# Streamed products of a two-layer trunk: plain float32 matmuls on the landed tiles instead of float32r high and low parts

## The chip, the cores and the metric

One core of a Trainium2 chip runs the whole kernel in one launch. The metric is the device time of one execution in microseconds (us), the median of several executions. The profile's span, from the first to the last instruction, is shorter than that time by what lies before and after.

## What is computed

A decoder trunk of two layers on 272 tokens (16 meta tokens and 256 of the sequence) with 1024 features, everything in float32. In each layer the normed tokens go through one wide input product, whose columns feed three mixers; the gated mixer outputs are summed and go through an output product. Layer 0 ends with a dense SwiGLU (hidden size 2816), layer 1 with a top-2-of-8 choice of SwiGLU experts (hidden size 3584).

```python
for layer in range(DEPTH):                      # DEPTH = 2
    u = rmsnorm(h, attn_norm[layer])
    (...) = jnp.split(u @ w_in[layer], offsets, axis=-1)
    o_mla = mla_branch(...)                     # attention, 8 heads
    o_gla = gla_branch(...)                     # chunked linear attention, 4 heads
    o_hgrn = hgrn2_branch(...)                  # the same with other gates
    gates = jax.nn.sigmoid(gate_logits).reshape(B, L, N_BRANCH, D_MODEL)
    mixed = (gates[:, :, 0] * (o_mla @ w_mla_o[layer])
             + gates[:, :, 1] * (o_gla @ w_gla_o[layer])
             + gates[:, :, 2] * (o_hgrn @ w_hgrn_o[layer]))
    h = h + mixed @ w_out[layer]
    u = rmsnorm(h, ffn_norm[layer])
    if layer % 2 == 0:
        h = h + swiglu(u, w_ff_gate[i], w_ff_up[i], w_ff_down[i])
    else:
        h = h + moe_swiglu(u, w_router[i], b_router[i], w_exp_gate[i], w_exp_up[i], w_exp_down[i])
```

## The kernel before

Activations lie transposed in SBUF: features on the 128 partitions, tokens along the free axis, so a tensor of 1024 features is 8 slices of 128 x 272. The weights of the layers are cut into jobs (`layer_jobs`, `ff_jobs`), each with one weight tile of 512 KB (128 x 1024): 8 blocks of 128 x 128, contracted one after another into one PSUM bank (for `wo`, the mixers' output weights, 4 blocks for each of two banks; for `fd`, the down product, three tiles of 8, 8 and 6 blocks fill one bank). A block against the tokens is a product: 128 x 128 weights, 272 columns, or 256 in those jobs of layer 1 whose meta tokens nobody asks for (`live`). There are 220 jobs.

The five instruction queues each run the list of jobs `g` in order. SyncE (SP) loads tile `g` into the landing tile `raw[g % RAW]`, waiting for job `g - RAW` to have been multiplied; RAW is 6. ScalarE (ACT) copies the landed tile to `hi` in the type float32r, two to three jobs ahead (`split_hi`, L721 to L728; LOOK = 3). VectorE (DVE) takes `raw - hi` as `lo` (`split_lo`, L1033 to L1040), written over the landed tile. The moving operands are split in the same way: the normed tokens U (`norm`, UH L758 and UL L1052), the gated mixer outputs (OH and OL, L1204 to L1206, and for attention the steps `ot`, L882 and L1283), the mixture (UH L821, UL L1180), the feed-forward's input (XH L741, XL L1162) and hidden values (HH L1155, HL L1157). TensorE (PE) waits for both parts and makes each product of three matmuls, float32r by float32r (`product`, L1589 to L1594):

```python
MM(ps, h, xh_, start=first, stop=False)
MM(ps, h, xl_, start=False, stop=False)
return MM(ps, l, xh_, start=False, stop=last)
```

The jobs alternate between two PSUM banks. A job's result is taken out by ACT or DVE (`evacuate`, `finish`), and a new job waits until the bank of the job before last is free (`drained`).

Between the halves of the jobs stand the steps of the mixers: `build_schedule` puts each step (`mla_steps`, `la_steps`) at a half job, and ACT's and DVE's parts of it up to two halves later (LATE). Their matmuls are plain float32 (for example L1668, the attention's queries: `wuq` block by latent slice, 2 for each of 8 heads and 2 layers; L1708, probabilities by values; L1771, chunk products). GpSimd (POOL) adds squares for the norms and one of the gated terms.

A norm needs all 8 slices of the residual hT: squares on ACT (L736), sums over partitions by a matmul with ones (L1582, L1587), a root on ACT (Ln L747, Exp L749; ahead of it a table load, L960 issued by `preload_act_table_set`), the scaling on DVE (L1047), and then the splits. The first product of the layer waits for slice 0 (`u_ready`).

After the last mixer output weight, SP starts loading expert chunks of 1 MB (14 buffers). The experts' loop (L1907 gate and up, L1924 down) uses plain float32 matmuls with 32-column stationary blocks, four side by side in the array's column groups; it runs once per expert with up to 96 tokens, here 8 times 42 chunks.

Of the kernel before, what the change touches and what calls it, by code (L numbers as in the profile page):

```python
# [18 lines left out]
F32, F32R, I32 = mybir.dt.float32, mybir.dt.float32r, mybir.dt.int32  # L19
# [4 lines left out]
P = 128  # L24
D = 1024
KD = D // P
META = 16
# [25 lines left out]
RAW, HI, LOOK, LOOK_LO = 6, 4, 3, 2  # L53
# [157 lines left out]
def mla_steps(layer):  # L211
    out = [("ss", 0), ("vm", 0)]
    for h in range(0, HEADS, 2):
        for s in ("qk", "nrm", "sc", "rc", "pt"):
            out += [(s, h), (s, h + 1)]
        out += [("pv", h + 1)]
    return [(layer, s, i) for s, i in out + [("ot", t) for t in range(4)]]
# [27 lines left out]
def build_schedule():  # L245
# [4 lines left out]
    for layer in range(DEPTH):  # L250
# [9 lines left out]
        heads = [s for s in mla if s[1] != "ot"]  # L260
# [6 lines left out]
        for s in mla[len(heads):]:  # L267
            side.setdefault(end + s[2] // 2, []).append(s)
# [15 lines left out]
def bass_hybrid_trunk(nc, A, out):  # L284
# [7 lines left out]
    for layer, kind, i in jobs:  # L292
        n = 2 if kind == "wo" else 1
        j = dict(part=parts, parts=n, out=outputs, exp=nexp, silu=nsilu, gate=ngate)
        parts += n
        outputs += n if kind != "fd" else int(i % 3 == 2)
        nexp += kind in ("q", "r", "hg")
        ngate += kind == "gate"
        nsilu += kind in ("q", "r", "hg", "fu")
        of_job.append(j)  # L300
# [11 lines left out]
    ACT_PART = {"ss", "vm", "qk", "nrm", "sc", "rc", "pt", "ot", "gz", "pre", "scan", "mul1", "mul2", "vt", "kt",  # L312
                "o"}
    DVE_PART = {"ss", "qk", "ks", "nrm", "sc", "rc", "pt", "pv", "ot", "gz", "scan", "mul1", "mul2", "mul3", "kt",
# [3 lines left out]
    MLA_NAMES = {"ss", "vm", "qk", "ks", "nrm", "sc", "rc", "pt", "pv", "ot"}  # L318
# [22 lines left out]
    with ExitStack() as ctx:  # L341
# [33 lines left out]
        landing = ExitStack()  # L375
# [10 lines left out]
        OH = sb("OH", [P, 4, T], F32R, tok)  # L386
        OL = sb("OL", [P, 4, T], F32R, tok)
# [37 lines left out]
        HH = sb("HH", [P, NF, T], F32R, dense)  # L425
        HL = sb("HL", [P, NF, T], F32R, dense)
        XH = sb("XH", [P, KD, T], F32R, dense)
        XL = sb("XL", [P, KD, T], F32R, dense)
# [25 lines left out]
        late = sb("late", [P, 2924])  # L454
# [22 lines left out]
        hi_made, lo_made = sem("hi_made"), sem("lo_made")  # L477
# [4 lines left out]
        mix_done, mixed_hi = sem("mix_done"), sem("mixed_hi")  # L482
        x_hi, x_ready = sem("x_hi"), sem("x_ready")
# [11 lines left out]
        u_whole, u_hi, u_split = sem("u_whole"), sem("u_hi"), sem("u_split")  # L495
# [56 lines left out]
        def squares_of_act(phase, m):  # L552
# [3 lines left out]
        need_u = {g: n for n, g in enumerate(g for g, (_, k, i) in enumerate(jobs)  # L556
                                             if i == 0 and k in ("dq", "wout"))}
        whole_before = {0: 0, 2: 1, 3: 2}
# [157 lines left out]
        def _(act):  # L716
# [3 lines left out]
            def split_hi(g):  # L720

                layer, kind, i = jobs[g]
                n = tile_source(layer, kind, i)[1]
                n = n[0] * n[1]
                act.wait_ge(landed[g % RAW], 16 * (g // RAW + 1))
                if g >= HI:
                    act.wait_ge(stream_done, of_job[g - HI]["part"] + of_job[g - HI]["parts"])
                A_(hi[g % HI][:, 0:n], raw[g % RAW][:, 0:n], ACT.Copy).then_inc(hi_made, 1)  # L728

# [8 lines left out]
            def raw_hi(m):  # L738

                drained(act, norm_after[1] + m)  # L740
                A_(XH[:, m, :], hT[:, m, :], ACT.Copy,  # L741
                   scale=par[:, 0, PCOL["ffn"] + m:PCOL["ffn"] + m + 1]).then_inc(x_hi, 1)
# [8 lines left out]
            def norm(phase):  # L751
# [4 lines left out]
                for k in range(KD):  # L756
                    act.wait_ge(u_whole, KD * whole_before[phase] + k + 1)
                    A_(UH[:, k, :], mixed[:, k, :], ACT.Copy).then_inc(u_hi, 1)  # L758

# [11 lines left out]
            def evacuate(g):  # L771
# [23 lines left out]
                elif kind == "fg":  # L795
                    x = ez[:, j["silu"] % 2, c]
# [16 lines left out]

            def mixture_hi(g):

                layer, kind, i = jobs[g]
                if kind == "wo" and ORDER[i // 4] == 2:
                    for m in (2 * i, 2 * i + 1):
                        act.wait_ge(mix_done, mixed_by(layer, 0, m))
                        c = live(layer, kind)  # L820
                        A_(UH[:, m, c], mixed[:, m, c], ACT.Copy).then_inc(mixed_hi, 1)  # L821

            def mla(layer, name, i):
# [54 lines left out]
                elif name == "ot":  # L878

                    act.wait_ge(mla_dve, N(layer, "pv", 2 * i + 1, "dve"))  # L880
                    act.wait_ge(stream_done, J(layer, "wo", 11)["part"] + 2)
                    A_(OH[:, i, asks(layer):], OT[:, i, asks(layer):], ACT.Copy).then_inc(mla_act, 1)  # L882
# [60 lines left out]
            split_hi(0)  # L943
            norm(0)
            for g in range(1, LOOK):
                split_hi(g)
# [4 lines left out]
            for g in range(NG):  # L951
                if g + LOOK < NG:
                    split_hi(g + LOOK)
                if g in norm_before:
                    if g in ff_start:
                        square(phase, KD - 1)
                        raw_hi(KD - 1)
# [5 lines left out]
                for half in range(2):  # L963
                    if half == 0 and g:
                        mixture_hi(g - 1)
                    if half == 0 and g in squares_at:
                        square(*squares_at[g])
                        if squares_at[g][0] == 1:
                            raw_hi(squares_at[g][1])
# [58 lines left out]
        def _(dve):  # L1028
# [4 lines left out]
            def split_lo(g):  # L1033

                layer, kind, i = jobs[g]
                n = tile_source(layer, kind, i)[1]
                n = n[0] * n[1]
                dve.wait_ge(hi_made, g + 1)
                TT(lo[g % RAW][:, 0:n], raw[g % RAW][:, 0:n], hi[g % HI][:, 0:n].bitcast(F32),  # L1039
                   ALU.subtract).then_inc(lo_made, 1)  # L1040
# [35 lines left out]
            def evacuate(g):  # L1076
# [57 lines left out]
                elif kind in ("wout", "fd"):  # L1134
# [3 lines left out]
                    if kind == "wout" and layer == DEPTH - 1:  # L1138

                        drained(dve, o)  # L1140
                        TS(mixed[:, m, c], hT[:, m, c], gains[-1][:, m:m + 1], None, ALU.mult).then_inc(u_whole, 1)
                elif kind == "fg":
# [3 lines left out]
                    if i >= 2:  # L1146
                        dve.wait_ge(silu_done, j["silu"] - 1)
                    TT(ez[:, j["silu"] % 2, :], ps, rr[:], ALU.mult).then_inc(free, 1)
# [883 lines left out]
```

## Time and profile before

| what | value |
|---|---|
| median of 3 runs | 1753.08 us (1751.44 to 1755.46) |
| span of the profiled execution | 1735.9 us |
| median less span | 17.2 us |
| PE busy | 1694.7 us, 98% of the span |
| PE weight loads | 1414.8 us, 81% |
| DVE busy | 676.6 us, 39% |
| ACT busy | 579.9 us, 33% |
| POOL busy | 123.7 us, 7% |
| chain that ended last, by engine | PE 87%, ACT 5%, DVE 3%, DMA 2% |
| mean granted TensorE clock | 0.994 |
| HBM read | 476.65 MB, 279 GB/s over the span |

The profiled execution's own time is its span and what lies around it; the runs' times are of other executions of the same kernel. Busy is the time in which an engine has at least one instruction under way. Matmuls are pipelined: one matmul's duration runs from its start to its modelled end, and the next starts before that end. So neither durations nor busy times are a price; the distance from start to start is. PEld is the loading of stationary blocks, which runs beside the matmuls. A line stands for a place in the code, x for the number of records.

### The profile page before, as it was taken

Reading aid. Unit: us, or ns where it says so; the run is one execution under the profiler, and the core shown is the slowest. Engines: PE = TensorE matmul, PEld = TensorE weight load, DVE = VectorE, ACT = ScalarE, POOL = GpSimd, SP = SyncE. Lnnn points to the kernel's source line nnn. Section 1 sums busy time; section 2 is a strip of 40 time slices with the busy share of each in tenths; the row PEclk is TensorE's granted clock in tenths of the full one; section 3 lists DMA queues with packets and bytes.
Section 4 is the critical chain, followed back from the end, with each engine's and each line's share of the span. In section 5 each row is a group of like instructions: output and inputs, shape, how many; then the busy total and the mean of one; then the engine's idle time right before and its main releaser. Section 6 shows DMA issues by size and latency. Waiting matters only on the chain.

```text
span 1735.9 us, 50787 instructions
## 1 busy us (share of the span) xinstructions
PE 1694.7 (98%) x22518; PEld 1414.8 (81%) x22518; DVE 676.6 (39%) x1309; ACT 579.9 (33%) x1190; POOL 123.7 (7%) x126
## 2 busy tenths in 40 slices
PE   8999999999998999999999999999999999999997
PEld 7999989999997999998877777777777777777754
DVE  7768687776646768777201010010100101001010
ACT  6778776543345777885300000000000000000000
POOL 0000001100010000002120201102011020110200
PEclk9999999999999999999999999999999999999999
DMA  6434334455454434335999999999999999999994
GB/s 227 134 98 134 122 110 146 158 178 175 161 176 162 137 120 135 126 130 167 419 413 419 401 419 408 411 419 402 418 409 411 419 401 415 403 403 416 386 418 192
DMA packets 89903, 485.98 MB, mean 280 GB/s; under 512 B 12684, under 2 KB 15660, under 8 KB 46416
## 3 DMA queue, kind: packets, MB, share of 16 engines
q1 hardware_dynamic: 83936, 476.12, 70.5%
q0 software_dynamic: 5616, 6.57, 1.6%
q8 instruction: 179, 2.93, 0.7%
q14 instruction: 28, 0.23, 0.0%
q10 hardware_dynamic: 144, 0.13, 0.0%
HBM read 476.65 MB, written 7.40 MB: 279 GB/s over the span
## 4 chain that ended last, share of the span: by engine, by line
PE 87%; ACT 5%; DVE 3%; DMA 2%; issue 1%; SPq 0%; POOLq 0%; POOL 0%; ACTq 0%; DVEq 0%
PE bank L1907 32%; PE bank L1924 17%; PE bank L1592 11%; PE bank L1594 10%; PE bank L1593 10%; DMA chunk<-in_w_exp 2%; ACT hi L728 1%; PE bank L1668 1%; PE bank L1708 1%; PE bank L1771 1%; PE bank L1787 1%; ACT ez L765 0%; DVE lo L1039 0%; DVE S L1346 0%; PE bank L1760 0%
## 5 line engine op out<-in xcount | busy, mean ns | idle before, releaser
L1907 PE MATMUL bank<-chunk,xt 128*32 128x256 f32 x10752 | 582.4, 379 | 1.8 <-DMA chunk<-in_w_exp 0.9
L1907 PEld LDWEIGHTS bank<-chunk,xt 128*32 128x32 f32 x10752 | 419.8, 110 | 162.5 <-DMA chunk<-in_w_exp 1.9
L1592 PE MATMUL bank<-UH,hi 128*128 128x272 f32 (+1 forms) x1024 | 309.4, 302 | 8.9 <-DVE UL L1052 5.6
L1594 PE MATMUL bank<-UH,lo 128*128 128x272 f32 (+1 forms) x1024 | 295.3, 288 | 0.0
L1593 PE MATMUL bank<-UL,hi 128*128 128x272 f32 (+1 forms) x1024 | 294.2, 287 | 0.0
L1924 PE MATMUL bank<-chunk,turned_hs 128*32 128x256 f32 x5376 | 291.7, 379 | 0.0
L1541 DVE TENSOR_TENSOR hs<-sg,bank 128x512 f32<-128x512 f32 x24 | 16.5, 688 | 693.5 <-PE bank L1907 693.5
L1039 DVE TENSOR_TENSOR lo<-raw,hi 128x1024 fp32r<-128x1024 f32 (+1 forms) x220 | 265.7, 1213 | 42.2 <-ACT hi L728 41.8
L1924 PEld LDWEIGHTS bank<-chunk,turned_hs 128*32 128x32 f32 x5376 | 208.3, 110 | 81.7
L728 ACT ACTIVATE hi<-raw 128x1024 fp32r<-128x1024 f32 (+1 forms) x220 | 229.5, 1044 | 107.1 <-PE bank L1594 105.5
L1592 PEld LDWEIGHTS bank<-UH,hi 128*128 128x128 f32 x1024 | 194.5, 190 | 19.5 <-issue 15.7
L1017 ACT ACTIVATE sg<-bank 128x512 f32<-128x512 f32 (+1 forms) x32 | 19.0, 595 | 553.0 <-PE bank L1907 553.0
L1593 PEld LDWEIGHTS bank<-UL,hi 128*128 128x128 f32 x1024 | 195.2, 191 | 0.3
L1594 PEld LDWEIGHTS bank<-UH,lo 128*128 128x128 f32 x1024 | 194.6, 190 | 0.0
L1024 ACT ACTIVATE ysb<-bank,pairs 128x256 f32<-128x256 f32 x24 | 9.6, 471 | 283.7 <-PE bank L1924 283.7
L1592 PE MATMUL bank<-XH,hi 128*128 128x272 f32 x352 | 102.3, 291 | 0.0
L1594 PE MATMUL bank<-XH,lo 128*128 128x272 f32 x352 | 102.0, 290 | 0.0
L1593 PE MATMUL bank<-XL,hi 128*128 128x272 f32 x352 | 101.5, 288 | 0.0
L695 POOL DMA_INDIRECT y_rows<-ysb,pairs x21 | 33.5, 1596 | 546.0 <-ACT ysb L1024 541.8
L1593 PEld LDWEIGHTS bank<-XL,hi 128*128 128x128 f32 x352 | 66.5, 189 | 0.0
L1592 PEld LDWEIGHTS bank<-XH,hi 128*128 128x128 f32 x352 | 66.4, 189 | 0.0
L1594 PEld LDWEIGHTS bank<-XH,lo 128*128 128x128 f32 x352 | 66.3, 188 | 0.0
(335 smaller groups left out, 1775.2 us busy)
## 6 DMA issues: line engine op xcount, KB each, us to landing
chunk<-in_w_exp SPq DMA_DIRECT2D x336, 1024.0 KB, 23.5
raw<-in_w_dense SPq DMA_DIRECT2D x212, 512.0 KB, 3.3
raw<-in_w_dense SPq DMA_DIRECT2D x8, 384.0 KB, 3.2
wuq<-in_w_uq SPq DMA_DIRECT2D x2, 1024.0 KB, 8.4
hT<-in_tokens SPq DMA_DIRECT2D x4, 272.0 KB, 3.5
wukv<-in_w_ukv SPq DMA_DIRECT2D x2, 512.0 KB, 9.0
y_rows<-acc SPq DMA_DIRECT2D x1, 1024.0 KB, 18.7
u_rows<-u_strips SPq DMA_DIRECT2D x1, 1024.0 KB, 19.2
```

Source lines behind the costliest of these rows:

```text
L695: pool.indirect_dma_start(y_rows[:], bass.IndirectOffsetOnAxis(rows[:, t, 0:1], 0), ysb[:, t, :], None, compute_op=ALU.add).then_inc(y_add ...
L728: A_(hi[g % HI][:, 0:n], raw[g % RAW][:, 0:n], ACT.Copy).then_inc(hi_made, 1)
L1017: A_(sg[p0:P, 0:2 * DQ], bank[0][0:n, 0:2 * DQ], ACT.Silu)
L1039: TT(lo[g % RAW][:, 0:n], raw[g % RAW][:, 0:n], hi[g % HI][:, 0:n].bitcast(F32), ALU.subtract).then_inc(lo_made, 1)
L1592: MM(ps, h, xh_, start=first, stop=False)
L1593: MM(ps, h, xl_, start=False, stop=False)
L1594: return MM(ps, l, xh_, start=False, stop=last)
L1668: ins = MM(Ma[:, 0:T], wuq[:, t, i * P:(i + 1) * P], dqT[:, t, :], start=t == 0, stop=t == 1)
L1708: ins = MM(bank[2][VDIM * q:VDIM * q + VDIM, lo_:T], vtok[:, b, c], keys[:, q, w_], start=b == 0, stop=b == 2)
L1771: ins = MM(L[:, n * P:(n + 1) * P], KE[a:b, t, c], QE[a:b, t, c], start=True, stop=True)
L1907: ins = MM(bank[b_ + t // 2][q * ROWS:(q + 1) * ROWS, t % 2 * DQ:(t % 2 + 1) * DQ], xt[:, t, kt0 + r, :], w_[:, (r * NQ + q) * DQ:(r * NQ ...
L1924: ins = MM(bank[4 + t // 2][q * ROWS:(q + 1) * ROWS, t % 2 * DQ:(t % 2 + 1) * DQ], turned_hs[:, at:at + ROWS], w_[:, (r * NQ + q) * DQ:(r ...
```

## The change

The high and low parts are gone. `product` is one plain float32 matmul on the landed tile, with plain float32 moving operands: U (written by the norm's scaling), `mixed` itself for the output product, OG and OT for the mixers' outputs, XF and H in the feed-forward. `split_hi`, `split_lo`, `raw_lo`, `mixture_hi`, the steps `ot` and their semaphores are removed. The memory goes to ten landing tiles instead of six; the buffer `late`, which keeps the experts' chunks above what the layers still use, shrinks to 748 columns. The order of jobs and side steps is the same. The first product of `wout` waits per slice for the mixture, the first of `fd` for the last hidden slice, and the router's logits read U.

```diff
-RAW, HI, LOOK, LOOK_LO = 6, 4, 3, 2
+RAW = 10
...
-        heads = [s for s in mla if s[1] != "ot"]
+        heads = mla
...
-        raw = [sb(f"raw{i}", [P, 1024], c=landing) for i in range(RAW)]
-        landing.close()
-
-        lo = [sb(f"lo{i}", [P, 1024], F32R, mix) for i in range(RAW)]
-        hi = [sb(f"hi{i}", [P, 1024], F32R, mix) for i in range(HI)]
-        UH = sb("UH", [P, KD, T], F32R, mix)
-        UL = sb("UL", [P, KD, T], F32R, mix)
+        raw = [sb(f"raw{i}", [P, 1024], c=mix) for i in range(RAW)]
+        U = sb("U", [P, KD, T], c=mix)
...
             def norm(phase, gain):

                 dve.wait_ge(norm_r, phase + 1)
-                for k in range(KD + 2):
-                    if k < KD:
-                        STT(mixed[:, k, :], hT[:, k, :], gain[:, k:k + 1], rr[:], ALU.mult, ALU.mult).then_inc(u_whole, 1)
-                    if k >= 2:
-
-                        m = k - 2
-                        dve.wait_ge(u_hi, KD * whole_before[phase] + m + 1)
-                        TT(UL[:, m, :], mixed[:, m, :], UH[:, m, :].bitcast(F32), ALU.subtract).then_inc(u_ready, 1)
+                for k in range(KD):
+                    STT(U[:, k, :], hT[:, k, :], gain[:, k:k + 1], rr[:], ALU.mult, ALU.mult).then_inc(u_ready, 1)
...
                 elif kind == "fu":
                     dve.wait_ge(stream_done, j["part"] + 1)
                     st.wait()
-                    x = ez[:, j["silu"] % 2, :]
-                    TT(x, x, ps, ALU.mult).then_inc(free, 1)
-                    drained(dve, o)
-                    st(CP(HH[:, i, :], x))
-                    st.wait()
-                    TT(HL[:, i, :], x, HH[:, i, :].bitcast(F32), ALU.subtract).then_inc(silu_done, 1)
+                    TT(H[:, i, :], ez[:, i % 2, :], ps, ALU.mult).then_inc(free, 1)
...
-            def product(ps, g, k, row, xh_, xl_, first, last, c0=0):
-
-                h, l = hi[g % HI][:, c0:c0 + P], lo[g % RAW][:, c0:c0 + P]
-                MM(ps, h, xh_, start=first, stop=False)
-                MM(ps, h, xl_, start=False, stop=False)
-                return MM(ps, l, xh_, start=False, stop=last)
+            def product(ps, g, x, first, last, c0):
+
+                return MM(ps, raw[g % RAW][:, c0:c0 + P], x, start=first, stop=last)
...
                 if half == 0:
-                    pe.wait_ge(hi_made, g + 1)
-                    pe.wait_ge(lo_made, g + 1)
+                    pe.wait_ge(landed[g % RAW], 16 * (g // RAW + 1))
...
-                            pe.wait_ge(mla_dve, N(layer, "ot", k, "dve"))
-                        ins = product(bank[oo % 2][:, c], g, k, k, OH[:, k, c], OL[:, k, c], k == 0, k == 3,
-                                      k * 256 + half * P)
+                            pe.wait_ge(mla_dve, N(layer, "pv", 2 * k + 1, "dve"))
+                        x = (OG if i >= 4 else OT)[:, k, c]
+                        ins = product(bank[oo % 2][:, c], g, x, k == 0, k == 3, k * 256 + half * P)
...
+                    elif kind == "wout":
+                        if i == 0:
+                            pe.wait_ge(mix_done, mixed_by(layer, 0, k))
+                        x = mixed[:, k, c]
```

## Rows read from the trace of the kernel before

**Rows 1.** The page: busy time, share of the span, instructions of each engine

```profile
PE 1694.7 (98%) x22518; PEld 1414.8 (81%) x22518; DVE 676.6 (39%) x1309; ACT 579.9 (33%) x1190; POOL 123.7 (7%) x126
```

**Rows 2.** Busy times by stage; last: granted clock, DMA share, GB/s

```profile
core 0: us, PE busy (x) PEld busy (x) DVE busy (x) ACT busy (x) POOL busy (x), PEclk, DMA share, GB/s
...
12.41:18.55 6.14, 5.63 (x25) 4.70 (x25) 5.72 (x15) 4.05 (x7) 0.00 (x0) 0.72 1.02 420
18.55:531.80 513.25, 505.11 (x3937) 487.80 (x3938) 355.18 (x661) 306.24 (x604) 21.90 (x20) 1.00 0.44 145
531.80:545.00 13.20, 7.87 (x38) 6.89 (x37) 9.68 (x23) 7.84 (x16) 0.00 (x0) 0.74 0.44 175
...
852.53:1724.65 872.12, 870.98 (x16128) 628.16 (x16128) 69.54 (x120) 36.22 (x85) 83.44 (x84) 1.00 1.00 404
```

**Rows 3.** Groups by line and shape: busy us, mean ns of one, idle before

```profile
L1592 PE MATMUL bank<-UH,hi 128*128 128x256 f32 x320 | 94.7, 296 | 0.8 <-DVE O L1129 0.6 <-DVE UL L1180 0.3
...
L1592 PE MATMUL bank<-OH,hi 128*128 128x256 f32 x96 | 27.9, 291 | 2.4 <-DVE OL L1206 1.5 <-DVE O L1129 0.9
...
L1039 DVE TENSOR_TENSOR lo<-raw,hi 128x1024 fp32r<-128x1024 f32 (+1 forms) x220 | 265.7, 1213 | 42.2 <-ACT hi L728 41.8
```

**Rows 4.** PE's timeline, feed-forward and last output product: start us, duration us

```profile
340.03 0.29 PE L1592 MATMUL bank<-XH,hi 128*128 128x272 f32 x1
...
341.93 0.29 PE L1592 MATMUL bank<-XH,hi 128*128 128x272 f32 x1
...
815.87 0.28 PE L1592 MATMUL bank<-UH,hi 128*128 128x256 f32 x1
...
821.20 0.28 PE L1592 MATMUL bank<-UH,hi 128*128 128x256 f32 x1
```

**Rows 5.** Line 1668 alone (min/median/max ns), and PE's timeline at one head

```profile
L1668 PEld LDWEIGHTS bank<-dqT,wuq x64: 187/189/193, 42.7 to 743.8; 128*128 128x128 f32 x64
L1668 PE MATMUL bank<-dqT,wuq x64: 390/392/396, 42.9 to 744.0; 128*128 128x272 f32 x64
...
42.87 1.08 PE L1668 MATMUL bank<-dqT,wuq 128*128 128x272 f32 x4
43.78 0.62 PE L1670 MATMUL bank<-dqT,wukv 128*128 128x272 f32 x2
```

**Rows 6.** The chain of work that ended last, one expert: start us, us, what

```profile
852.53 72.73 PE bank L1907 x1344
```

**Rows 7.** PE's waits up to 840 us: us in total, times, longest

```profile
PE bank L1592 <- DVE UL L1052: 5.6, 2, 2.8
PE bank L1708 <- ACT ptf L877: 4.0, 4, 1.0
PE bank L1771 <- DVE S L1346: 3.2, 4, 1.4
PE bank L1592 <- DVE OL L1206: 2.9, 2, 1.5
PE bank L1592 <- DVE O L1129: 2.7, 6, 0.6
PE bank L1587 <- ACT gt L736: 2.5, 1, 2.5
...
PE bank L1592 <- DVE HL L1157: 1.4, 1, 1.4
```

**Rows 8.** Timelines at the two norm starts: start us, us, what, idle before

```profile
9.44 1.23 DVE L1039 TENSOR_TENSOR lo<-raw,hi 128x1024 fp32r<-128x1024 f32 x1 [1.48 <-ACT hi L728]
10.59 1.32 DVE L1047 SCALAR_TENSOR_TENSOR mixed<-hT,par,rr 128x272 f32<-128x272 f32 x3
...
12.41 0.36 PE L1592 MATMUL bank<-UH,hi 128*128 128x272 f32 x1 [2.74 <-DVE UL L1052]
...
533.10 1.28 ACT L960 ACT_TABLE_LOAD   x1
...
536.63 1.33 DVE L1047 SCALAR_TENSOR_TENSOR mixed<-hT,par,rr 128x272 f32<-128x272 f32 x3 [3.08 <-ACT rr L749]
...
538.45 0.57 PE L1592 MATMUL bank<-UH,hi 128*128 128x272 f32 x1 [2.85 <-DVE UL L1052]
```

More of the change, by code:

```diff
@@ L17 @@
 from concourse import mybir
-F32, F32R, I32 = mybir.dt.float32, mybir.dt.float32r, mybir.dt.int32
+F32, I32 = mybir.dt.float32, mybir.dt.int32
 ALU = mybir.AluOpType
@@ L216, in mla_steps @@
         out += [("pv", h + 1)]
-    return [(layer, s, i) for s, i in out + [("ot", t) for t in range(4)]]
+    return [(layer, s, i) for s, i in out]
 def la_steps(layer, unit):
@@ L718, in _ @@
             A_ = nc.scalar.activation
[L720 to L728, printed above, removed]
             def square(phase, m):
@@ L736, in square, with feed @@
                 A_(gt[:, m, :], hT[:, m, :], ACT.Square).then_inc(norm_sq, 1)
-            def raw_hi(m):
+            def feed(m):
                 drained(act, norm_after[1] + m)
-                A_(XH[:, m, :], hT[:, m, :], ACT.Copy,
-                   scale=par[:, 0, PCOL["ffn"] + m:PCOL["ffn"] + m + 1]).then_inc(x_hi, 1)
+                A_(XF[:, m, :], hT[:, m, :], ACT.Copy,
+                   scale=par[:, 0, PCOL["ffn"] + m:PCOL["ffn"] + m + 1]).then_inc(x_ready, 1)
             def root(phase):
@@ L812, in evacuate @@
                     sigmoid(gate_of(b, m)[:, c], ps, gate_made, (free, o // 2 + 1))
[L814 to L821, printed above, removed]
             def mla(layer, name, i):
@@ L877, in mla @@
                     A_(ptf[:, p, :], Mb[:, 0:384], ACT.Copy).then_inc(mla_act, 1)
[L878 to L882, printed above, removed]
             def la(unit, name, i):
@@ L956, in _ @@
                         square(phase, KD - 1)
-                        raw_hi(KD - 1)
+                        feed(KD - 1)
                         root(phase)
@@ L968, in _ @@
                         if squares_at[g][0] == 1:
-                            raw_hi(squares_at[g][1])
+                            feed(squares_at[g][1])
                     if half == 1:
@@ L1171, in finish @@
                 if kind == "fg":
-                    x = ez[:, j["silu"] % 2, :]
+                    x = ez[:, i % 2, :]
                     dve.wait_ge(fg_silu, i + 1)
                     st(TT(x, x, rr[:], ALU.mult))
-                if kind == "wout" and layer == 0 and i < KD - 1:
-                    raw_lo(i)
-                if kind == "wo" and ORDER[i // 4] == 2:
-                    for m in (2 * i, 2 * i + 1):
-                        dve.wait_ge(mixed_hi, KD * layer + m + 1)
-                        TT(UL[:, m, c], mixed[:, m, c], UH[:, m, c].bitcast(F32), ALU.subtract).then_inc(u_ready, 1)
                 if kind == "f":
@@ L1394, in _ @@
             norm(0, gains[0])
-            for g in range(1, LOOK_LO):
-                split_lo(g)
             l0, l1 = (par[:, l, PCOL["lb"]:PCOL["lb"] + 4] for l in range(2))
@@ L1624, in stream @@
                 if kind == "fd" and i == 0 and half == 0:
[L1625 removed]
+                    drained(pe, J(layer, "fu", NF - 1)["out"])
                 for k in range(*((0, 4) if half == 0 else (4, n))):
@@ L1632, in stream @@
                             pe.wait_ge(x_ready, k + 1)
-                        xx = XH[:, k, :], XL[:, k, :]
+                        x = XF[:, k, :]
+                    elif kind == "wout":
+                        if i == 0:
+                            pe.wait_ge(mix_done, mixed_by(layer, 0, k))
+                        x = mixed[:, k, c]
                     else:
                         if g in need_u:
-                            pe.wait_ge(u_ready, 8 * need_u[g] + k + 1)
-                        xx = UH[:, k, c], UL[:, k, c]
-                    ins = product(bank[o % 2][:, c], g, k, k, *xx, first and k == 0, last and k == n - 1, k * P)
+                            pe.wait_ge(u_ready, KD * need_u[g] + k + 1)
+                        x = U[:, k, c]
+                    ins = product(bank[o % 2][:, c], g, x, first and k == 0, last and k == n - 1, k * P)
                 if half == 1:
```

91 lines of the change are left out of this document (23 added, 68 removed).

## The prediction

> **What bounds the kernel now.** I read the page's busy line first: TensorE (PE) is busy 98% of the span [rows 1], so the question is what its time is made of. The busy times by stage [rows 2] show two stages. Up to 837 us the layers stream; in the longest stretch there PE is busy 505 of 513 us, DVE 355, ACT 306, and the DMA engines 44%: PE is the bound, the vector engines are near but not at theirs, the weights come easily. From 852.53 to 1724.65 the experts run, PE busy throughout, DMA share 1.00. The change leaves the experts' code alone. What matters is the price of one 128x128 product in the layers, and how much of PE's time there is waiting.
>
> **How many products.** By the code a layer has 64 tiles of 8 products and 12 of 8 (4 by 2 halves), 608 in all, and the feed-forward 44x8 + 8x22 = 528: 2x608 + 528 = 1744. The rows count 320 + 96 = 416 of them with 256 columns (layer 1) [rows 3], so 1328 have 272.
>
> **The price before.** A product is three float32r matmuls. In the timeline five products start between 340.03 and 341.93: 0.380 us each at 272 columns; fifteen between 815.87 and 821.20: 0.355 at 256 [rows 4]. 1328x0.380 + 416x0.355 = 652 us of the 825 us from 12.41 to 837.5.
>
> **The price after.** Plain float32 matmuls are there already, in the attention's steps. The trap is in the record: its mean is 392 ns for one, which looks close to the 290 ns of a float32r one, but these are latencies, and matmuls overlap. Two things decide. First the count: line 1668 is executed 2 layers x 8 heads x 2 = 32 times and has 64 records [rows 5]; the float32r lines have one record per call. So a plain product is two records. Second the pitch: four such records start at 42.87 and the next group at 43.78, 0.91 us, so 0.229 a record, each with its own 128-column weight load [rows 5]. A plain product is 2x0.229 = 0.458 us at 272 columns. The experts check it: 1344 records, that is 672 products that go four side by side, 168 full widths, in 72.73 us: 0.432 each at 256 columns [rows 6]; times 272/256 that is 0.459. So: 1328x(0.458-0.380) = +104, 416x(0.432-0.355) = +32, together **+136 us**. All of it is on the path, since PE is the bound and each product stands in PE's queue.
>
> Each of the two records takes twice the 272 columns at the full clock (544 / 2.4 GHz = 227 ns), so the product streams its columns four times, against three times before. Priced by that alone, a fourth pass would cost what a float32r matmul does, 0.127 us at 272 and 0.118 at 256 columns [rows 4]: 0.507 a product, and 1328x0.127 + 416x0.118 = +217 for the change. The pitch of whole records, 0.458 a product, is measured on the same engine and tile shape, so I take +136 and keep +217 as a rival. The Trainium skill (FP8 and Floating Point Precision, TensorE Precision Notes) says that true FP32 is four passes through the array; by it alone, at the price of a float32r pass, the sum would be +217, and the trace agrees with the count but not with that price.
>
> **What it takes away on DVE and ACT.** All 220 tile splits go (DVE's subtractions alone are 265.7 us [rows 3], ACT's Copies stand ahead of them), and the splits of U, the gated outputs, the mixture and the hidden values. None of it is on the path except where PE waits. Nothing takes its place: the landed tile is read directly, and PE's wait is now for the DMA. A tile of 524 KB every 8x0.458 = 3.7 us asks 142 GB/s, a third of the 420 that the DMA reaches [rows 2], and less than before at 3.0 us a tile. Cost nothing: the cover is nine tiles of lead, 33 us of PE's work; were it gone, PE would wait for each landing. On SP's queue the ten tiles mean that the last layer's final loads no longer wait for its second output tile, so the experts' chunks start about two tiles sooner. Their loop is paced by PE from its first item, so I take nothing for it (up to 2 us of gain).
>
> **PE's waits, term by term** [rows 7], each wait some 0.15 us longer than listed, as a matmul's modelled end overlaps the next start:
> - The two norm starts. At the first, the product waits for a tile's split on DVE (9.44), then product, copy, subtraction of U: 10.59 to 12.41 [rows 8]. Now one DVE operation of about 0.5 lies between: U is there at about 11.1 at the latest, and up to 0.7 earlier as the split goes from ahead of it: -1.8. At the second, the table load (533.10, 1.28) stands behind a split copy on ACT that waited for the last tiles; now ACT has nothing else there and loads it under the matmuls: -1.9. From the first scaled tile (536.63) to the product (538.45) 1.8 us become 0.5: -1.3. Together **-5**.
> - Behind each start eight products took twice their time: 12.41 to 18.55 is 6.1 us against 8x0.380 = 3.0, because of three operations a tile and a granted clock of 0.72 there, 0.74 in the second [rows 2]. One DVE operation a tile (0.44, [rows 8]) is just faster than a product (0.458), so that part goes. Whether the clock still falls to the half, after a shorter idle time, no row shows: if it does, I keep 1.7 of 3 us at each start. Between -2.2 and -5.6; I take **-4**.
> - The first product behind the last gate (OL, 2.9 in 2) and the feed-forward's down start (HL, 1.4): two of three DVE operations in line go, and PE's queue ahead is longer: **-4** of 4.3 + 0.45, between -2 and -4.7.
> - Output tiles waiting for a bank (O, 2.7 in 6): per tile of 8x0.380 = 3.0 us DVE had a split of 1.2 [rows 3] and six operations of about 0.44, 3.8 us in all; now four of them, 1.8 us per 3.7. **-4**, with the small ones; at least -2.
> - The waits of the attention and state steps (ptf 4.0, S 3.2, and smaller ones; with overlaps about 11 us): a chain of ACT, DVE and PE, in which a step queues behind a split (1.2 us on DVE, [rows 3], and a Copy of the same tile on ACT). Splits gone, slots 20% longer (0.458 to 0.380): I take **-10**; none at least, 11 at most.
>
> Sum: +136 - 27 = +109. The profile's span is 1735.9 and the median of the runs 1753.1, so 17.2 us lie around the span and stay. 1753.1 + 109 = **1862 us**. Over the bounds the waits give back 11 to 30, the price per product is good to 3 ns (5 us): 1850 to 1881.
>
> **Rivals.**
> 1. The side steps' waits are latency, not load: PE still reaches them too early and they stay. For it: the four ptf waits come to 1.0 us each, alike in both layers. Against it: splits sit right in the chain. Time 1872 to 1877.
> 2. The fourth pass at full price: in a long stream a plain product costs four float32r matmuls, 0.507. For it: only fours and pairs of full-width plain records exist in the trace. Against it: their pitch, and the experts' rows, which have 0.432 for thousands. 1753 + 217 - 27 = 1943.
> 3. The other side: the two records of a line are an artefact of the record, and a product costs one, 0.229. Then -1328x0.151 - 416x0.139 = -258, the waits stay, as the slots shrink: 1495. It decides at the product: the change stops being slower where the mean product costs less than 0.374 + 27/1744 = 0.390 us. Against it: the 32 calls took 64 pitches of PE's time, and the experts' products show the same doubling [rows 6]; their span would fit no other count.
> 4. The layers are held elsewhere (a semaphore or the landing), so the product's price is hidden: no change, 1753. PE's 505 of 513 us speak against it.
>
> **Numbers.** Forecast 0.80, rival 1 0.14, rival 2 0.03, rival 3 0.02, rival 4 0.01. The range 1850 to 1881 holds the first two, with their bounds. 0.2%, 3.5 us, is about what a measurement of this kernel can tell from no change; faster 0.02, within it 0.01, slower 0.97.
>
> **What would show it.** In the profile after: one product line with 2x1744 = 3488 records, 229 ns apart at 272 columns; DVE and ACT busy about 300 us less and 250 less; PE's waits on UL, OL, HL gone and on ptf and S near zero; the second norm's table load over before its last square is due; the experts' 872 us unchanged, starting about 109 us later. A pitch other than 229 would make the forecast wrong at once; waits left at ptf would make rival 1 right.

## The result and the profile after

The changed kernel takes **1865.24 us** (1863.37 to 1866.42, 4 runs) beside 1752.26 for the kernel before: ratio 1.0636, interval 1.0619 to 1.0653, that is 113 us slower. 1862 was forecast, with 1850 to 1881 as the range.

The page of the changed kernel: busy times, the chain that ended last by engine, and the costliest groups.

```profile
PE 1838.8 (99%) x20774; PEld 1494.6 (80%) x20774; DVE 386.5 (21%) x965; ACT 356.6 (19%) x930; POOL 113.3 (6%) x126
...
PE 97%; DVE 1%; issue 1%; DMA 0%; SPq 0%; ACT 0%; POOLq 0%; POOL 0%; DVEq 0%; ACTq 0%
...
L1810 PEld LDWEIGHTS bank<-chunk,xt 128*32 128x32 f32 x10752 | 468.5, 110 | 129.4 <-issue 18.9
L1494 PE MATMUL bank<-U,raw 128*128 128x272 f32 (+1 forms) x1792 | 432.1, 393 | 2.7 <-DVE U L989 1.7
...
L1494 PE MATMUL bank<-XF,raw 128*128 128x272 f32 x704 | 161.7, 392 | 0.0
...
L1494 PE MATMUL bank<-H,raw 128*128 128x272 f32 x352 | 80.9, 393 | 0.6 <-DVE H L1087 0.6
```

DVE is busy 290 us less and ACT 223 us less than before [rows 1], and the chain that ended last was 87% PE and is 97% PE: the relief can have bought no more than PE's waits, which follow below. All products now stand at one line, 1494: 1792 + 704 + 352 records shown, with the mixers' and output products 3488 in all, twice 1744. The price can be read from the page alone: the feed-forward's gate and up products (XF) have 704 records in 161.7 us of PE without a gap, 0.230 a record and 0.459 us a product.

The same stages as [rows 2] (us of the stage, then busy PE, PEld, DVE, ACT, POOL; granted clock; DMA share; GB/s):

```profile
core 0: us, PE busy (x) PEld busy (x) DVE busy (x) ACT busy (x) POOL busy (x), PEclk, DMA share, GB/s
...
16.00:527.00 511.00, 510.92 (x2449) 418.92 (x2448) 159.36 (x417) 160.90 (x438) 10.65 (x14) 1.00 0.36 128
...
613.00:618.00 5.00, 5.00 (x16) 3.80 (x16) 4.67 (x13) 0.00 (x0) 0.00 (x0) 0.67 1.02 415
...
965.62:1852.50 886.88, 881.95 (x16128) 701.91 (x16128) 69.55 (x120) 36.23 (x85) 83.56 (x84) 1.00 0.98 392
```

In the long stretch PE is idle for 0.1 us of 511 (8 of 513 before), with DVE and ACT busy a third of the time. And PE's waits up to 970 us, which answer to [rows 7] (total, times, longest):

```profile
PE bank L1494 <- DVE U L989: 1.7, 1, 1.7
...
PE bank L1494 <- DMA C<-in_consts: 1.0, 1, 1.0
...
PE bank L1494 <- DVE H L1087: 0.6, 1, 0.6
PE bank L1490 <- ACT gt L712: 0.5, 1, 0.5
PE bank L1674 <- DVE S L1256: 0.5, 1, 0.5
```

ptf, OL, O, Q and the mixture's UL are gone; the norm starts' UL, 5.6 in two, became U, 1.7 in one; HL 1.4 became H 0.6, S 3.2 became 0.5, gt 2.5 became 0.5. One wait is new, for the constants' landing before the first product. The second norm's start, to be laid beside [rows 8]:

```profile
600.24 1.28 ACT L914 ACT_TABLE_LOAD   x1
609.88 0.43 ACT L712 ACTIVATE gt<-hT 128x272 f32<-128x272 f32 x1 [8.35 <-DVE hT L1074]
...
612.11 2.98 DVE L989 SCALAR_TENSOR_TENSOR U<-hT,par,rr 128x272 f32<-128x272 f32 x7 [2.26 <-ACT rr L725]
...
612.75 1.53 PE L1494 MATMUL bank<-U,raw 128*128 128x272 f32 x3 [1.67 <-DVE U L989]
```

The table load lies 8 us ahead of the square, as it no longer stands behind a tile's copy, and the first product starts 0.64 us after the scaling does, not 1.82.

Where the time went, by the starts of matmuls in the two traces:

| from, to | before | after | difference |
|---|---|---|---|
| start, first product | 12.4 us | 10.7 us | -1.7 |
| first product, end of the last layer's products | 825.1 | 938.0 | +112.9 |
| router and gather, up to the experts' loop | 15.0 | 16.9 | +1.9 |
| loop, first to last matmul | 871.6 | 886.4 | +14.8 |

Of the second row, the feed-forward's 528 products took 201.6 us before and 243.6 after, 42.0 more, with 0.7 less of waiting (first XH or XF product to the last HH or H product). The first three rows make +113.1, which is the whole difference of the medians. The last row makes the spans differ by 128 us (1735.9, 1863.9), and no step of the prediction has it. So that came first.

### The profile page after: what moved, and what is told of

Its sections match the earlier page's. It is cut to its first block, busy times and chain, and to the rows that moved or that the text cites. A ratio compares the mean times of both kernels' runs of the same rounds, so it can differ in the third digit from the quotient of the medians.

```text
span 1863.9 us, 46420 instructions
## 1 busy us (share of the span) xinstructions
PE 1838.8 (99%) x20774; PEld 1494.6 (80%) x20774; DVE 386.5 (21%) x965; ACT 356.6 (19%) x930; POOL 113.3 (6%) x126
## 4 chain that ended last, share of the span: by engine, by line
PE 97%; DVE 1%; issue 1%; DMA 0%; SPq 0%; ACT 0%; POOLq 0%; POOL 0%; DVEq 0%; ACTq 0%
PE bank L1494 43%; PE bank L1810 32%; PE bank L1827 16%; PE bank L1571 1%; PE bank L1611 1%; PE bank L1663 1%; PE bank L1690 1%; PE bank L1674 0%; PE bank L1589 0%; PE bank L1685 0%; PE bank L1784 0%; DMA C<-in_consts 0%; PE bank L1581 0%; PE bank L1641 0%; PE bank L1559 0%
## 5 line engine op out<-in xcount | busy, mean ns | idle before, releaser
L1810 PEld LDWEIGHTS bank<-chunk,xt 128*32 128x32 f32 x10752 | 468.5, 110 | 129.4 <-issue 18.9
L1494 PE MATMUL bank<-U,raw 128*128 128x272 f32 (+1 forms) x1792 | 432.1, 393 | 2.7 <-DVE U L989 1.7
L1494 PEld LDWEIGHTS bank<-U,raw 128*128 128x128 f32 x1792 | 332.7, 191 | 66.4 <-issue 7.6
L1494 PE MATMUL bank<-XF,raw 128*128 128x272 f32 x704 | 161.7, 392 | 0.0
L1494 PEld LDWEIGHTS bank<-XF,raw 128*128 128x128 f32 x704 | 133.8, 190 | 27.6
L1494 PE MATMUL bank<-H,raw 128*128 128x272 f32 x352 | 80.9, 393 | 0.6 <-DVE H L1087 0.6
L1494 PEld LDWEIGHTS bank<-H,raw 128*128 128x128 f32 x352 | 66.8, 190 | 14.7 <-issue 1.0
L1494 PE MATMUL bank<-OG,raw 128*128 128x272 f32 (+1 forms) x256 | 60.7, 387 | 0.0
L1494 PE MATMUL bank<-mixed,raw 128*128 128x272 f32 (+1 forms) x256 | 58.3, 387 | 0.0
L1494 PEld LDWEIGHTS bank<-mixed,raw 128*128 128x128 f32 x256 | 48.3, 190 | 8.1
```

The source lines that it names most:

```text
L1494: return MM(ps, raw[g % RAW][:, c0:c0 + P], x, start=first, stop=last)
L1810: ins = MM(bank[b_ + t // 2][q * ROWS:(q + 1) * ROWS, t % 2 * DQ:(t % 2 + 1) * DQ], xt[:, t, kt0 + r, :], w_[:, (r * NQ + q) * DQ:(r * NQ ...
```

## The experiments

### The experts' loop: 872 or 886 us

`before_again` is the kernel before, unchanged.

> The kernel before, once more, to find why its profiled span (1735.9 us) lies 17 us under its runs while the changed kernel's lies 1.7 under. Theory A, the experts' loop has a fast and a slower way to run and the first profile caught the fast one: spans of these runs are near 1750.6 us, and the profile shows the loop at about 886 us instead of 872, with short stops of PE that nothing in the program explains (as the changed kernel has them). Theory B, something outside the span takes 15 us more in the kernel before: spans near 1736 again, times 1752.

1752.82 us (1751.23 to 1757.42), ratio 1.0003 (0.9991 to 1.0016). The profiled run took 1751.23 us, its span is 1749.5: 1.7 us lie around a span, not 17. The stage of the loop, and its weight loads in the page's groups:

```profile
852.51:1738.00 885.49, 881.25 (x16128) 746.34 (x16128) 69.54 (x120) 36.20 (x85) 83.45 (x84) 1.00 0.99 399
```

```profile
L1907 PEld LDWEIGHTS bank<-chunk,xt 128*32 128x32 f32 x10752 | 497.6, 110 | 99.1 <-issue 18.5
```

The loop starts where it did (852.51 and 852.53) and takes 885 us. `after_again` is the changed kernel, unchanged:

> The changed kernel once more. Theory A of the run before: its experts' loop takes 886 us or, where this run is lucky, 872 with a span near 1849; the layers end within 1 us of where they did (945 us). Theory C, the change itself slows the loop: 886 again, and the kernel before stays at 872.

1865.83 us, span 1864.1, loop from 966.06 to 1852.3 us: 886 again. So theory A holds: the loop takes 885 to 887 us in these profiles of both kernels, and the first profile of before had caught an execution whose own time must have been near 1737.6 us (1735.9 + 1.7, an estimate), below every timed run. The change has no part in it. What differs inside is small stops of PE for which nothing in the program is late ("issue"). In `before_again`, `after` and `after_again` 22 or 23 of PE's starts in the loop lie over 0.45 us apart, which is 11 to 12 us beyond the usual pitch; in the first profile it is 2, 1.6 us. They come once per expert, from the second on about 32 us in; in `before_again` those of the second expert fall together with GpSimd's three row gathers (line 687, 992.9 to 996.5 us). In the first profile the same gathers stop nothing. Why an execution has one or the other was not tried.

### Six landing tiles

`after_raw6` changes one number.

```diff
-RAW = 10
+RAW = 6
```

> The changed kernel with 6 landing tiles instead of 10. My theory: the tiles never bound, a tile is used every 3.7 us and lands in about 3.2; the layers are unchanged, the expert chunks start two tiles (7 us) later, and PE's loop does not need them sooner: within 2 us of the changed kernel, 1865. Rival, the lead matters: PE waits on landings in the layers or the loop starts short of chunks, over 1870.

1863.57 us (1862.33 to 1866.9), ratio to before 1.0627 (1.0601 to 1.0653): the changed kernel's time. First to last product takes 936.3 us (938.0 with ten). The ten tiles are worth nothing that these runs show.

### The price of a product by itself

`before_ff_plain` is the kernel before with the feed-forward jobs in a set whose tiles are not split and whose products are one matmul; XH and HH become float32 and XL, HL go.

```diff
+    PLAIN = {g for g, (layer, kind, i) in enumerate(jobs) if kind in ("fg", "fu", "fd")}
...
             def product(ps, g, k, row, xh_, xl_, first, last, c0=0):
+                if g in PLAIN:
+                    return MM(ps, raw[g % RAW][:, c0:c0 + P], xh_, start=first, stop=last)
```

> The kernel before with the feed-forward's 528 products alone plain (its tiles and operands are not split there). There PE hardly waits, so this shows the price of a product by itself: 528x(0.458-0.380) = +41 us, less 1 us for the shorter start of the down product: 1793. Rival, the pitch of plain matmuls in a long stream is not that of the fours read before (a fourth pass at 0.127): +67, 1819.

1797.48 us (1796.01 to 1798.89), ratio 1.0254 (1.0234 to 1.0273), +45.9 us. First to last product grew from 825.1 (825.2 in the run above) to 867.8 us, +42.6 for 528 products: 0.081 each, where 0.078 was read off, and 0.127 was the rival. The time is 4.5 us over the forecast of 1793. In its profile a further 3.3 us is one stop of PE at the loop's entry ("issue"), where none of the changed products stands; what makes it was not tried. The price stands, 3 ns a product above the one read off.

### Load or pace: what made PE wait before

The prediction gave the vanished waits to the splits. But two things changed for them at once: ACT and DVE have less to do, and PE comes 20% later to each step. Two kernels take them apart. `after_splits` is the changed kernel with both passes over each tile done again, for nothing, at their old places. It also goes back to six landing tiles, so its neighbour is `after_raw6`. The splits of the moving operands (U, the gated outputs, the mixture, the hidden values) stay away:

```diff
+            def split_hi(g):
+                r, c = tile_source(*jobs[g])[1]
+                act.wait_ge(landed[g % RAW], 16 * (g // RAW + 1))
+                if g >= HI:
+                    act.wait_ge(stream_done, of_job[g - HI]["part"] + of_job[g - HI]["parts"])
+                A_(part[g % HI][:, 0:r * c], raw[g % RAW][:, 0:r * c], ACT.Copy).then_inc(hi_made, 1)
...
+            def split_lo(g):
+                r, c = tile_source(*jobs[g])[1]
+                dve.wait_ge(hi_made, g + 1)
+                x = part[g % HI][:, 0:r * c]
+                TT(x, raw[g % RAW][:, 0:r * c], x, ALU.subtract).then_inc(lo_made, 1)
...
+                    pe.wait_ge(lo_made, g + 1)
```

> The changed kernel with the tiles' two splitting passes given back (a Copy on ACT and a subtraction on DVE for each of the 220 tiles, at their old places, PE waiting for them; their results unused) and 6 landing tiles. Theory load: the waits of the attention and state steps and of the output tiles came from these passes, so 8 to 15 us come back: 1873 to 1880. Theory pace: the slower product (0.458 for 0.380 us) alone gives ACT and DVE the time they lacked: under 4 us come back, 1865 to 1869. Neither moves the 229 ns pitch of PE's records.

1868.53 us (1867.21 to 1869.52), ratio 1.0647 (1.0624 to 1.0671): 3.3 us above the changed kernel and 5.0 above `after_raw6`. PE's waits:

```profile
PE bank L1515 <- ACT gt L721: 2.5, 1, 2.5
PE bank L1519 <- DVE U L1009: 1.7, 1, 1.7
...
PE bank L1700 <- DVE S L1276: 0.5, 1, 0.5
```

At the slow pace the tiles' passes cost in one place above all: the second norm's table load stands behind a copy again, and the wait for the last square is back at its 2.5 us. In that longer idle time the granted clock fell and stayed at its lower level (1.2 GHz) for 6.8 us; in `after_raw6` it did not fall at this place. First to last product takes 4.8 us more than there (941.1 to 936.3): 2.5 of it ahead of the second norm's first product, 1.9 in the eight products behind it. Neither ptf nor O returns.

`after_pace` keeps all splits away and takes the pace back, by giving most products fewer columns. Its results are incomplete by intent, and it has one execution, the profiled one:

```diff
+                of_wo = jobs[g][1] == "wo"
+                if c0 >= (256 if of_wo else P):
+                    wide = x.shape[-1]
+                    n = {(False, 272): 219, (False, 256): 205, (True, 272): 209, (True, 256): 195}[of_wo, wide]
+                    ps, x = ps[:, 0:n], x[:, 0:n]
```

> The changed kernel (no splitting pass anywhere) at the old kernel's pace: only the first product of each job, or of each half of an output job, has all columns, the others 195 to 219 of them, so that a product costs 0.380 us on average at 272 columns and 0.355 at 256 as before (the last tokens' sums are left incomplete, so the choice of experts, and with it the experts' loop, may differ: only the layers are compared). Theory pace: PE's waits on ptf, S, Q and V come back, 6 us or more of the 9 us before; its first product to the last output product takes 808 to 815 us. Theory load: they stay near zero, under 1.5 us, and the stage takes 796 to 803 us (825 before, 938 in the changed kernel).

First to last product takes 807.9 us, just under the 808 to 815 of theory pace and well over the 803 of theory load. The waits say why:

```profile
PE bank L1679 <- DVE S L1256: 3.2, 4, 1.4
PE bank L1499 <- DVE U L989: 1.7, 1, 1.7
...
PE bank L1655 <- ACT V L878: 0.4, 2, 0.2
```

The wait for S, 3.2 us in four, is exactly that of before [rows 7]: a chain of DVE that PE reaches too early with the splits and without them. Of the two changes only pace cures it. ptf (4.0 before), O and Q are gone here too, so of the side steps' waits 3.6 us are there, where theory pace had 6 or more and theory load under 1.5: each theory is right for a part. Taking the splits away is enough to make ptf, O and Q vanish (`after_pace`); with the slower pace they stay away even when the tiles' passes are back (`after_splits`). Whether the slower pace would also cover the splits of the moving operands no run shows. The 825.1 us of before split like this: without any split, at the same pace, 807.9, which is 17 us that the splits made, as load or as steps of a chain (the narrower matmuls are by their columns some 2 us longer than meant, so rather 19); with the pace of plain products 938.0, which is 130 more where the products cost 136 by the prediction's prices. What is left as gain by pace is an estimate of 4 to 6 us.

`after_splits_table` has the two unused passes and the table load ahead of the copy that waits:

```diff
+                if g in norm_before and g not in ff_start:
+                    act.preload_act_table_set("natural_log_exp_and_others")
+                    norm(phase)
                 if g + LOOK < NG:
                     split_hi(g + LOOK)
```

> The changed kernel with the two unused splitting passes given back, as before (1868.5 us), but in layer 1 the table load and the norm's steps on ACT ahead of the tile's copy, which waits for the last feed-forward job. Theory: the 3 us that the passes cost at this pace all come from that one place (PE's wait for the last square is 2.5 us there, 0.5 in the changed kernel): 1865 to 1866, and that wait back at 0.5. Rival, the load costs at many places a little: 1868.

1862.80 us (1859.99 to 1864.71), ratio 1.0616 (1.0596 to 1.0636), and the wait for the square is 0.5 us again, as in the changed kernel:

```profile
PE bank L1515 <- ACT gt L721: 0.5, 1, 0.5
```

That is 5.7 us under `after_splits`, where 2.5 to 3.5 had been forecast (1865 to 1866), and within a microsecond of `after_raw6`. The granted clock doesn't fall at the second start here, and the eight products behind it take 3.7 us, not 5.7; the forecast had left that out. By the page DVE is busy for 631.9 us here and ACT for 566.1, 455 us more than in the changed kernel (386.5 and 356.6): nearly the whole cost of that work, at the slow pace, was the place of a table load and of the norm's steps in ACT's queue.

### Undoing the start alone

`before_plain_start` keeps float32r everywhere but in the first two jobs of each layer (PLAIN as above with `kind == "dq"`). The norm scales all eight slices before it splits any, and in layer 1 ACT has the table load and the norm's steps ahead of the copy that waits for the last tile, as in the run above:

```diff
-                for k in range(KD + 2):
+                for k in range(2 * KD):
...
-                    if k >= 2:
+                    if k >= KD:
...
-                        m = k - 2
+                        m = k - KD
...
+                if g in norm_before and g not in ff_start:
+                    act.preload_act_table_set("natural_log_exp_and_others")
+                    norm(phase)
+                    phase += 1
```

> The kernel before with the first two jobs of each layer (32 products) plain on the scaled tokens, the splits of U made behind the scaling, and the second norm's table load ahead of the wait for the last tile. Cost 32x0.078 = 2.5 us. Gain: at the first start the third job begins at about 18.3 instead of 21.6 us, at the second start 1 to 4.4 us earlier, by whether the clock falls to the half there: 1745 to 1748. Rival: the later splits of U make the third job wait (DVE needs 8x0.44 + 8x0.37 = 6.5 us for both, PE 7.3): no gain, 1751 to 1755.

**1745.82 us** (1743.59 to 1749.5), ratio 0.9965 (0.9950 to 0.9979): 5.7 us faster than the kernel before, in the forecast band. The experts' loop starts at 846.4 us, 6.1 earlier. Of the two waits for UL (5.6 us) one of 1.7 us for the scaled tokens is left:

```profile
PE bank L1602 <- DVE mixed L1057: 1.7, 1, 1.7
```

The third job begins at 19.2 us, not 21.6 (18.3 was forecast; it waits 0.95 us for its tile's split). What each of the three edits gives was not taken apart. This keeps every term of the product and beats both kernels. `before_start_pv` moves one of PE's steps besides:

```diff
-LATE = dict(ss=(0, 1), vm=(1, 0), qk=(0, 1), nrm=(0, 1), sc=(2, 1), rc=(1, 0), pt=(1, 1), pv=(0, 1),
+LATE = dict(ss=(0, 1), vm=(1, 0), qk=(0, 1), nrm=(0, 1), sc=(2, 1), rc=(1, 0), pt=(1, 1), pv=(1, 2),
...
-        for engine, late in zip(shares, (0, *LATE.get(s[1], (0, 0)))):
+        for engine, late in zip(shares, (int(s[1] == "pv"), *LATE.get(s[1], (0, 0)))):
```

> The run before and, besides, PE's probabilities-by-values step (and DVE's copy of it) one half job later. Theory: PE comes to this step 1.0 us before ACT's copy of the transposed probabilities, four times; half a job later (1.5 us) the copy is there, so 4 to 4.6 us more go: 1741 to 1744. Rival, the chain behind it (next head's queries wait for DVE's copy of the result) is as late: the wait moves to the next step and the time stays with the run before.

1745.97 us (1744.61 to 1746.57), ratio 0.9963 (0.9949 to 0.9977): nothing gained over the run before, as the rival has it. The 4.0 us for ptf went, and 3.0 us came in the step of the next head's queries (L1686, DVE's copy OT); the wait for S above it was there before:

```profile
PE bank L1789 <- DVE S L1356: 3.2, 4, 1.4
PE bank L1686 <- DVE OT L1289: 3.0, 4, 0.9
```

### Fewer passes instead of more

If a pass is what counts, the kernel before has one that might go: low part of the weight by high part of the tokens.

```diff
-                MM(ps, h, xl_, start=False, stop=False)
-                return MM(ps, l, xh_, start=False, stop=last)
+                return MM(ps, h, xl_, start=False, stop=last)
```

> The kernel before without the third matmul of each product (low part of the weight by high part of the tokens is left out; all splits stay). A float32r matmul is 0.127 us at 272 columns and 0.118 at 256, so 1328x0.127 + 416x0.118 = 217 us less on PE. Theory pace: the waits of the attention and state steps and of the banks grow as the slots shrink under a load that stays; PE then waits 25 to 60 us more than the 24 us it waits now, 1560 to 1595. Theory latency and load independent of pace: the waits stay as they are, 1535.

1646.41 us (2 runs, 1644.67 and 1648.16), ratio 0.9395 (0.9370 to 0.9419): 105 us gained of the 217 that the passes cost, and neither theory's number. The bound has moved: from 20 to 300 us DVE is busy for 224 and ACT for 217 of 280 us. PE's longest waits:

```profile
PE bank L1592 <- DVE Q L1113: 13.1, 8, 2.2
PE bank L1592 <- DVE O L1120: 11.3, 8, 2.0
PE bank L1770 <- DVE S L1346: 9.7, 6, 2.5
PE bank L1592 <- DVE O L1129: 8.6, 6, 1.5
PE bank L1746 <- ACT V L919: 6.7, 4, 2.3
```

The waits listed for the layers come to some 87 us, against 25 before. With them goes more of the lower clock: 82 us of the layers, in sixteen separate stretches, against 10 us in two before (mean granted clock 0.972 against 0.994). At half the full clock 72 us more of it cost up to 36 us of work, an estimate. That the waits bring the lower clock is the obvious reading; no run changes one without the other. `before_two_no_lo` has two matmuls a product too, and also drops DVE's subtraction:

```diff
-                TT(lo[g % RAW][:, 0:n], raw[g % RAW][:, 0:n], hi[g % HI][:, 0:n].bitcast(F32),
-                   ALU.subtract).then_inc(lo_made, 1)
+                dve.sem_inc(lo_made, 1)
```

> The kernel with two float32r passes a product of before, also without DVE's subtraction for each of the 220 tiles (nothing reads it there): 266 us of DVE less. With it the two-pass kernel took 1646 us and waited some 110 us more than its products ask. Theory: DVE was its bound, then most of the waits go: 1550 to 1575. Rival, ACT's copies and the latency of the chains hold it as much: over 1600.

1615.41 us (1613.97 to 1616.58), ratio 0.9220 (0.9204 to 0.9235), where the rival had over 1600 and the theory that DVE was the bound had 1550 to 1575: that theory is out. In layer 0 ACT is now the busiest helper by far; the same stretch of this kernel and of the next one:

```profile
20.00:300.00 280.00, 249.65 (x1778) 227.28 (x1777) 146.28 (x391) 223.70 (x506) 11.11 (x14) 0.95 0.44 144
```

```profile
20.00:300.00 280.00, 258.29 (x1894) 236.30 (x1894) 178.74 (x454) 193.60 (x475) 11.11 (x14) 0.97 0.48 157
```

`before_two_shared` makes the one copy of a tile on ACT for even jobs and on DVE for odd ones:

```diff
+                if g % 2:
+                    return
...
+                if g % 2 == 0:
+                    return
...
-                dve.wait_ge(hi_made, g + 1)
-                TT(lo[g % RAW][:, 0:n], raw[g % RAW][:, 0:n], hi[g % HI][:, 0:n].bitcast(F32),
-                   ALU.subtract).then_inc(lo_made, 1)
+                dve.wait_ge(landed[g % RAW], 16 * (g // RAW + 1))
+                if g >= HI:
+                    dve.wait_ge(stream_done, of_job[g - HI]["part"] + of_job[g - HI]["parts"])
+                CP(hi[g % HI][:, 0:n], raw[g % RAW][:, 0:n]).then_inc(lo_made, 1)
...
-                    pe.wait_ge(hi_made, g + 1)
-                    pe.wait_ge(lo_made, g + 1)
+                    pe.wait_ge((hi_made, lo_made)[g % 2], g // 2 + 1)
```

> The kernel with two float32r passes (the weights' low parts are left out) again, with the one remaining copy of each tile made on ACT for even jobs and on DVE for odd ones. Without the subtractions it took 1615 us, ACT busy 224 of 280 us in layer 0 and DVE 146, PE waiting some 75 us. Theory: ACT's load is the bound there, and with half its copies (about 115 us) on DVE most waits go: 1565 to 1590. Rival, the chains' latency at the short slots holds: 1600 or more.

**1590.75 us** (1587.95 to 1592.05), ratio 0.9069 (0.9050 to 0.9088), a hair over the forecast band: 25 us more for moving half of a copy. The fastest kernel of the study; it computes with weights rounded to float32r, so it is only for those who can spare their low parts. Its remaining wait for S is 9.2 us in six, the same as without the sharing: the load on ACT and DVE does not set this wait; that it is the latency of the chain is what remains, not a thing that a run isolates.

## Why the prediction was right

- **The price of a plain product.** 0.458 us read from four records in an attention step; 0.459 in 704 records in line. Two records per product: 3488 found. Rivals 2 (a fourth pass at 0.127, 1943 us) and 3 (one record, 1495 us) are out by the pitch and by the count, and `before_ff_plain` has 0.081 a product for a 0.078 forecast. The Trainium skill's four passes (FP8 and Floating Point Precision, TensorE Precision Notes) agree with twice 544 columns a product; what misleads is to price them like float32r matmuls: three of those cost 0.380 us at 272 columns, of which 0.340 are columns (816 at 2.4 GHz) and 0.040 are not; a plain product has 1088 columns (0.453 us) and 0.005 besides. What the 0.040 are no run takes apart. In the feed-forward the price before was on average 0.377, not 0.380 (0.379 from start to start for XH, 0.375 for HH), which is why 0.081 came out for 0.078; at 0.081 for these 528 the sum of +136 would be +138.
- **The tiles and the removed work at no cost.** Right: `after_raw6` is the changed kernel's time, and `after_splits` costs 5.0 us over it for all of the tiles' splits, nearly all of them at one place. Rival 4 falls with PE's 510.9 of 511 us.
- **PE's waits, -27.** By difference: 136 - 112.9 = 23 between first and last product, and 1.7 at the start: 25 (27 with the price of the feed-forward's products as measured). In `before_again` and `after_again` the start gives 0.3 and the rest 25. Term by term: the norm starts -5 forecast, -1.7 and -3.1 measured (6.7 us from the last square sum to the product became 3.5); OL, HL, O forecast -8, and of 7.0 us listed 0.6 are left; the side steps forecast -10, of ptf, S, Q and V some 9 us 0.5 are left. The bounds of the terms add up to 1854 to 1883, not to the 1850 to 1881 that the prediction gives; the time lies in both.
- **Rival 1, the waits are latency.** Out for the result, but half right about the cause. I had given all of the side steps' gain to the splits and the pace together. `after_pace` shows that S keeps its 3.2 us without any split, so that one term was pace; ptf goes by either. At the changed kernel's pace the tiles' splits brought back neither ptf nor O nor S.
- **The clock behind the starts, -4.** It fell in the second start only, for half as long as before (granted 0.67 over 5 us: 3.4 us at the lower level, 6.8 before); at the first it stayed at full. Against eight products at full pace the first start ran 3.1 us long before and 0.1 after, the second 2.6 and 1.8: 3.8 given back, so the middle was about right. It was so by the execution that the profile caught: in `after_again` and `after_raw6` the clock falls at neither start, and 5.5 are given back, near the upper bound of 5.6. What I did not have: in the gather ahead of the experts' loop the clock was at the lower level for 6.8 us, 3.4 before. That is the +1.9 of the table. It too differs between executions: `after_again` has 6.8, `after_raw6` 3.4, `before_again` none. What decides where the clock falls there no run shows.
- **What was wrong: "17.2 us lie around the span and stay".** 1.7 us lie around it. The rest was an execution of the kernel before whose experts' loop was 14 us shorter than in the next profile of the same kernel. That is also why the sign "the experts' 872 us unchanged" did not come true. As the sum was made from the median it did no harm; made from the span it would have missed by 15.

## What to carry to other kernels

Count records per call and measure start to start before pricing a matmul: 392 against 290 ns of duration hides 0.459 against 0.380 us of product. When both the load on the helper engines and PE's pace change, a vanished wait belongs to neither until each is changed alone; and an operation that waits for something late (a copy for the next tile) should stand behind, not ahead of, whatever the start of the next stage needs from the same engine (here 5.7 us). Where PE is the bound take away passes, and then look at once at what becomes the bound: of 217 us in passes 105 came at first, and another 56 by relieving DVE and ACT.

## What the runs showed of the hardware that I had not expected

- Two executions of the same program differ by 14 us in one loop, by stops of PE for which no semaphore is late: 872 us in one profile, 885 to 887 in the others of both kernels.
- Short waits strewn through a stage go with more of the lower clock: 10 us of the layers at the lower level in the kernel before, 82 us with the many more waits of the two-pass kernel (mean granted clock 0.994 and 0.972).
- The same program can have the clock fall at a stage's start in one execution and not in another: at the second norm's start 3.4 us at the lower level in `after`, none in `after_again`.
